# A hybrid decoder step: first two DeltaNet inverses merged among the last projection blocks, the chunk recurrence on plain keys, GpSimd left with gathers

**Profile.** One profiled execution on the slowest core, in us unless ns is written; L12 is line 12 of the kernel. 1 busy time (PEld: TensorE's weight loads), 2 busy tenths in 40 slices (PEclk: granted clock), 3 DMA queues, 4 the chain that ended last, 5 costly groups with the idle time before them and its releaser, 6 DMA issues.

```text
span 506.0 us, 8594 instructions; the slowest of 8 cores (497.0 to 506.0 us)
## 1 busy us (share of the span) xinstructions
PE 476.0 (94%) x3612; PEld 461.2 (91%) x3612; DVE 206.8 (41%) x440; ACT 145.1 (29%) x319; POOL 103.1 (20%) x98
## 2 busy tenths in 40 slices
PE   0899999999989999999999999969899999999996
PEld 0689999999989999999999899959899999999996
DVE  1796875664743089294303254723232000000003
ACT  1964644544554522031210331212111000000001
POOL 4000200000002871111025582448600000000000
PEclk9999999999999999999999997979999999999999
DMA  8704823101583821100718841549999999990001
GB/s 221 244 1 147 285 79 92 52 15 43 158 285 105 203 85 43 41 2 15 165 31 233 222 152 53 144 147 305 362 306 336 336 320 337 338 345 3 1 1 43
DMA packets 57192, 79.65 MB, mean 157 GB/s; under 512 B 15922, under 2 KB 41666, under 8 KB 56770
## 3 DMA queue, kind: packets, MB, share of 16 engines
q1 hardware_dynamic: 55618, 74.89, 47.3%
q0 software_dynamic: 1536, 4.21, 3.0%
HBM read 70.13 MB, written 8.97 MB: 156 GB/s over the span
## 4 chain that ended last, share of the span: by engine, by line
PE 89%; DMA 4%; DVE 2%; ACT 1%; another core or an unknown queue 1%; issue 1%; SPq 0%; DVEq 0%; ACTq 0%
PE PS L1749 11%; PE PS L1754 11%; PE PS L1588 11%; PE PS L1593 11%; PE PS L1589 11%; PE PS L1541 3%; PE PS L1686 3%; DMA lt_d<-lt_t 2%; PE PS L1671 2%; PE PS L1580 2%; DMA x_all<-xT 2%; PE PS L1452 2%; PE PS L1647 2%; PE PS L1622 2%; PE PS L1550 1%; PE PS L1481 1%
## 5 line engine op out<-in xcount | busy, mean ns | idle before, releaser
L1588 PE MATMUL PS<-act_hi,hi_a 128*128 128x342 f32 x360 | 116.0, 326 | 0.7 <-issue 0.7
L1589 PE MATMUL PS<-act_lo,hi_a 128*128 128x342 f32 x360 | 113.5, 320 | 0.0
L1589 PEld LDWEIGHTS PS<-act_lo,hi_a 128*128 128x128 f32 x360 | 68.0, 189 | 0.7 <-issue 0.5
L1588 PEld LDWEIGHTS PS<-act_hi,hi_a 128*128 128x128 f32 x360 | 68.0, 189 | 0.5 <-issue 0.2
L1593 PE MATMUL PS<-act_hi,lo_a 128*128 128x342 f32 x360 | 64.2, 320 | 0.0
L1749 PE MATMUL PS<-a_t,raw_c 128*128 128x130 f32 x512 | 59.1, 275 | 0.0
L1754 PE MATMUL PS<-u_t,raw_c 128*128 128x130 f32 x512 | 58.8, 275 | 0.0
L1593 PEld LDWEIGHTS PS<-act_hi,lo_a 128*128 128x128 f32 x360 | 58.3, 189 | 0.0
L1749 PEld LDWEIGHTS PS<-a_t,raw_c 128*128 128x128 f32 x512 | 58.2, 190 | 0.0
L1754 PEld LDWEIGHTS PS<-u_t,raw_c 128*128 128x128 f32 x512 | 58.0, 191 | 0.0
L445 POOL TENSOR_TENSOR lo_a<-raw_a,hi_a 128x1024 fp32r<-128x1024 f32 x8 | 19.2, 2398 | 165.9 <-ACT hi_a L785 165.9
(11 more groups left out here) (308 smaller groups left out, 738.9 us busy)
## 6 DMA issues: line engine op xcount, KB each, us to landing
raw_c<-wup SPq DMA_DIRECT2D x32, 512.0 KB, 13.5
raw_c<-wdn SPq DMA_DIRECT2D x32, 512.0 KB, 13.7
raw_a<-win SPq DMA_DIRECT2D x19, 512.0 KB, 5.1
x_all<-xT SPq DMA_DIRECT2D x3, 1368.0 KB, 15.1
wo_t<-wo SPq DMA_DIRECT2D x8, 512.0 KB, 10.3
ahead_b<-win SPq DMA_DIRECT2D x6, 512.0 KB, 10.0
kn_d<-nat SPq DMA_DIRECT2D x4, 512.0 KB, 3.9
bv_d<-nat SPq DMA_DIRECT2D x4, 512.0 KB, 5.2
```

Of the source, the lines that this page charges most:

```text
L1588: pe.matmul(out, hi[:, k, :], act_hi[:, g, k], start=(k == 0), stop=False)
L1589: pe.matmul(out, hi[:, k, :], act_lo[:, g, k], start=False, stop=False)
```

**Starting point.**

| what | value |
|---|---|
| median of 3 runs | 507.28 us (505.36 to 512.01) |
| profiled execution, its own time | 507.75 us |
| span of its slowest core (core 7) | 506.0 us; the other cores 497.0 to 503.0 us |
| TensorE busy | 476.0 us, 94% of the span |
| VectorE, ScalarE, GpSimd busy | 206.8, 145.1, 103.1 us |
| chain that ended last | 89% TensorE, 4% DMA, 2% VectorE, 1% ScalarE |
| MLP matmuls (two lines, 512 each) | 11% of the chain each |
| last projection matmul ends | 279.35 us |
| DeltaNet loop and first half of the output projection | 279.35 to about 371 us |
| 20th slice of 40 (240 to 253 us) | DMA engines busy 0.7, 165 GB/s |
| 350 to 400 us | DMA engines full, 317 to 358 GB/s; TensorE busy 80 of 80 us from 400 to 480 us |

**Reference program.**

```python
def gdn_chunked(q, k, v, g, beta, s0):
    ...
    decay = jnp.exp(jnp.where(incl, gc[..., :, None] - gc[..., None, :], -jnp.inf))
    kk = jnp.einsum('bhnid,bhnjd->bhnij', k, k)
    a = jnp.eye(C, dtype=jnp.float32) + jnp.where(strict, bt[..., :, None] * kk * decay, 0.0)
    rhs = jnp.concatenate([v * bt[..., None], k * (bt * jnp.exp(gc))[..., None]], axis=-1)
    sol = lax.linalg.triangular_solve(a, rhs, left_side=True, lower=True, unit_diagonal=True)
    u, w = sol[..., :DV_B], sol[..., DV_B:]
    ...
    def step(S, xs):
        u_n, w_n, qk_n, qg_n, kg_n, gl_n = xs
        v_new = u_n - jnp.einsum('bhcd,bhde->bhce', w_n, S)
        o = jnp.einsum('bhcd,bhde->bhce', qg_n, S) + jnp.einsum('bhcs,bhse->bhce', qk_n, v_new)
        S = S * gl_n[..., None, None] + jnp.einsum('bhcd,bhce->bhde', kg_n, v_new)
        return S, o
```

```python
def fox_attend(q, k, v, dq, dk, q_pos, k_pos):
    s = jnp.einsum('bqhd,bkhd->bhqk', q, k).astype(jnp.float32) * (HD_A ** -0.5)
    bias = jnp.swapaxes(dq, 1, 2)[:, :, :, None] - jnp.swapaxes(dk, 1, 2)[:, :, None, :]
    causal = k_pos[None, :] <= q_pos[:, None]
    s = jnp.where(causal, s + bias, -jnp.inf)
    p = jax.nn.softmax(s, axis=-1)
    return jnp.einsum('bhqk,bkhd->bqhd', p.astype(v.dtype), v)
```

**Patch.** The merges of the inverses of chunks 0 and 1 become four side tasks (y5, z5, y6, z6) in blocks 25 to 28 of the projection. For this the inversion on VectorE and the exchange of its result by DMA begin two blocks (the inversion: one block) earlier. The loop over pairs then merges only chunks 2 to 7. The recurrence no longer forms w and u. It multiplies the plain keys with the state (ks), takes VectorE's scaled difference from beta times v, and applies one matrix (mt, the inverse times the scaled keys) to it. The y5 matmuls write 128 columns where 64 are used, and z5 nearly so; the transposed half of z5 shrinks to 64 rows and 32 columns. ScalarE scales the keys, VectorE makes the page scores, one page at a time, and the weighted sum of the cached values is 8 matmuls of 512 columns and 4 small ones. GpSimd only gathers. MLP weights have 2 early buffers where there were 9.

```diff
+    (24, 0): ("qk", 1), (24, 2): ("pt", 1), (25, 0): ("av", 1), (25, 1): ("y5", 0), (25, 2): ("pv", 1),
+    (26, 0): ("qk", 2), (26, 1): ("z5", 0), (26, 2): ("pt", 2), (27, 0): ("av", 2), (27, 1): ("y6", 0), (27, 2): ("pv", 2),
+    (28, 0): ("qk", 3), (28, 1): ("z6", 0), (28, 2): ("pt", 3),
 }
 
 AUX_G = {
     (0, 0): ("av", 3), (0, 1): ("pv", 3), (0, 2): ("ot", 0), (0, 3): ("qb", 0), (0, 4): ("dec7", 0),
     (1, 0): ("bias", 0), (1, 1): ("pred", 0), (1, 2): ("outer", 0), (1, 3): ("qk7", 0), (1, 4): ("so", 0),
     (2, 2): ("mxt", 0), (2, 3): ("mall", 0), (2, 5): ("psum", 0),
-    (4, 2): ("spv", 0),
+    (3, 5): ("spv", 0), (4, 0): ("pt7", 0), (4, 1): ("spc", 0),
 }
+SCORES = [(0, 3), (0, 4), (0, 5), (1, 0), (1, 1), (1, 3), (1, 4), (1, 5)]
...
+        slot_at = [NAT_PLACE + 4096 * i for i in range(2)]
         EARLY = len(slot_at)
-        slot_at += [ACT_AT + 4096 * i for i in range(12)] + [X_AT + 4096 * i for i in range(4)] + [XT_AT + 4096 * i for i in range(4)]
+        slot_at += [ACT_AT + 4096 * i for i in range(6)] + [CK_AT + 4096 * i for i in range(4)]
+        BEHIND_KEYS = len(slot_at)
+        slot_at += [RING_A + 16384 + 4096 * i for i in range(3)] + [ACT_AT + 24576]
+        BEHIND_CHUNKS = len(slot_at)
+        slot_at += [ACT_AT + 4096 * i for i in range(7, 12)] + [X_AT + 4096 * i for i in range(4)] + [XT_AT + 4096 * i for i in range(4)]
...
-                if n == 20:
+                if n == 18:
...
-                if n == 26:
+                if n == 24:
...
+            def load_wo(k0, k1):
+
+                for k in range(k0, k1):
+                    sp.dma_start(wo_t[k][:, :], wo[k]).then_inc(wo_in, 16)
+
+            load_wo(0, 3)
+            load_chunk(4)
+            for t in range(6, NT):
+                load_triangles(t)
+            load_chunk(5)
+            load_wo(3, 6)
+            load_chunk(6)
+            load_chunk(7)
+            load_wo(6, KT)
             sp.wait_ge(aux_taken, taken(("outer", 0)))
             sp.dma_start(sssm_o, SS[:, :, :]).then_inc(out_done, 16)
 
             sp.wait_ge(aux_taken, taken(("so", 0)))
             sp.wait_ge(qg_ready, 1)
             sp.dma_start(xo_t[:, :, :], xT[2][:, :, own_cols(NO)]).then_inc(xo_in, 16)
-            for j in range(3, 7):
+            sp.wait_ge(prod_ready, NPG)
+            for j in range(EARLY):
                 load_mlp(j)
 
-            sp.wait_ge(prod_ready, 1)
-            for j in range(7, EARLY):
+
+            sp.wait_ge(x6_ready, NT - 2)
+            sp.wait_ge(kg_ready, NT)
+            sp.wait_ge(vn_ready, NT - 1)
+            for j in range(EARLY, BEHIND_KEYS):
                 load_mlp(j)
-
-
-            sp.wait_ge(x6_ready, NT)
-            sp.wait_ge(rk_ready, NT)
-            sp.wait_ge(kg_ready, NT)
-            sp.wait_ge(u_made, NT)
-            for j in range(EARLY, EARLY + 6):
+            sp.wait_ge(aux_taken, taken(("spv", 0)))
+            for j in range(BEHIND_KEYS, BEHIND_CHUNKS):
                 load_mlp(j)
             sp.wait_ge(s_ready, NT)
             sp.dma_start(ssm_o, ST[:, :, :]).then_inc(out_done, 16)
 
             sp.wait_ge(s_made, NT)
-            for j in range(EARLY + 6, len(STREAM)):
+            for j in range(BEHIND_CHUNKS, len(STREAM)):
...
-            for t in (*Y5, *Y6):
+            for t in Y5:
                 pool.memset(t[:, :, :], 0.0).then_inc(y_zero, 1)
             pool.memset(OT[:, :, SC:NO], 0.0).then_inc(y_zero, 1)
 
...
             for j in range(NPG):
-                last = pool.tensor_tensor(pages[:, j, :], pages[:, j, :], qb[:, :], ALU.mult)
...
+                if j % 2:
+                    pool.wait_ge(vn_ready, j // 2 + 1)
+                else:
+                    pool.wait_ge(s_ready, j // 2 + 1)
+                pool.indirect_dma_start(out=value_page(j), out_offset=None, in_=cache_v,
+                                        in_offset=bass.IndirectOffsetOnAxis(ap=idx[:, j:j + 1], axis=0)).then_inc(vpage_in, 16)
...
+                if name == "z5":
+                    for s in range(2):
+                        z5 = PS[:, 6, 256 * s:256 * s + 256].rearrange("p (h b w) -> p h b w", h=H, b=2)
+                        z5t = PS[64:128, 7, 128 * s:128 * s + 128].rearrange("p (h w) -> p h w", h=H)
+                        hs = slice(s * H, (s + 1) * H)
+                        for dst, src in ((X4[32:64, hs, 0:32], z5[32:64, :, 0, :]), (X4[96:128, hs, 64:96], z5[96:128, :, 1, :]),
+                                         (XT4[64:96, hs, 96:128], z5t[0:32])):
+                            last = act.activation(dst, src, ACT.Copy, scale=-1.0)
+                    last.then_inc(aux_taken, 1)
...
+            def scaled_keys(c):
+                act.wait_ge(g_in[c % 4], chunk_in(c))
                 if c >= 2:
-                    act.wait_ge(u_made, c - 1)
-                act.activation(WT[c % 2][:, :, :], heads(4), ACT.Copy, scale=-1.0).then_inc(wt_ready, 1)
+                    act.wait_ge(mt_made, c - 1)
+                for h in range(H):
+                    last = act.activation(KG[c % 2][:, h, :], kn_g[:, c % 4, h, :], ACT.Copy, scale=kgs[:, c, h:h + 1])
+                last.then_inc(kg_ready, 1)
+
+            def copy_mt(c):
+                act.wait_ge(mt_made, c + 1)
+                if c >= 2:
+                    act.wait_ge(s_made, c - 1)
+                act.activation(MT[c % 2][:, :, :], heads(4), ACT.Copy).then_inc(mt_ready, 1)
 
             for p in range(NT // 2 + 1):
                 c0 = 2 * p
                 for stage in range(6):
                     if p and stage == 1:
-                        negative_wt(c0 - 1)
-                    if p < NT // 2:
+                        copy_mt(c0 - 1)
+                    if p == 0 and stage == 3:
+                        scaled_keys(0)
+                        copy_mt(0)
+                        scaled_keys(1)
+                    if 0 < p < NT // 2:
                         if stage == 2:
                             for c in (c0, c0 + 1):
                                 corrected(c, z5_made, x5_ready, x5_parts(c))
                         if stage == 4:
                             for c in (c0, c0 + 1):
                                 corrected(c, z6_made, x6_ready, x6_parts(c))
+                            scaled_keys(c0)
                         if stage == 5:
-                            negative_wt(c0)
+                            copy_mt(c0)
+                            scaled_keys(c0 + 1)
...
+            def page_score(j):
+
+                if j == 0:
+                    dve.wait_ge(aux_taken, taken(("qb", 0)))
+                    dve.wait_ge(kpage_in, 16 * NPG)
+                dve.tensor_tensor(pages[:, j, :], pages[:, j, :], qb[:, :], ALU.mult).then_inc(prod_ready, 1)
+                dve.wait_ge(prod_ready, j + 1)
+                dve.tensor_reduce(pp[:, j, :], pages[:, j, :].rearrange("p (h d) -> p h d", h=H), AX.X, ALU.add).then_inc(score_ready, 1)
...
-                    if 22 <= n < 26 and g == 0:
-                        invert(8 * (n - 22), min(8 * (n - 21), SUB - 1))
-                if n == 21:
+                    if 21 <= n < 24 and g == 0:
+                        invert(*((0, 11), (11, 21), (21, SUB - 1))[n - 21])
...
-                dve.tensor_copy(VN[c % 2][:, :, :], heads(5)).then_inc(vn_ready, 1)
+                for h in range(H):
+                    last = dve.scalar_tensor_tensor(VN[c % 2][:, h, :], heads(5)[:, h, :], eN[:, c, 8 + h:9 + h], bv_g[:, c % 4, h, :],
+                                                    ALU.mult, ALU.subtract)
+                last.then_inc(vn_ready, 1)
...
+                if name == "pt7":
+                    pe.wait_ge(x6_ready, NT - 2)
+                    pe.wait_ge(aux_taken, taken(("qk7", 0)))
+                    for h in range(H):
+                        last = pe.matmul(heads(7)[:, h, :], X4[:, (NT - 1) * H + h, :], QKT[:, h, :], start=True, stop=True)
...
-                    pe.wait_ge(pv_added, 2)
+                    pe.wait_ge(sp_ready, 1)
+                    pe.wait_ge(vpage_in, 16 * NPG)
+                    for j in range(NPG):
+                        last = pe.matmul(PS[0:H, 7, :], pp[:, j, :], value_page(j), start=(j == 0), stop=(j == NPG - 1))
+                if name == "spc":
+                    pe.wait_ge(aux_taken, taken(("spv", 0)))
                     for h in range(H):
-                        for j in range(2):
-                            last = pe.matmul(PS[:, 7, h:h + 1], pages[:, j, h * P:(h + 1) * P], ones[:, 0:1], start=(j == 0), stop=(j == 1))
+                        last = pe.matmul(PS[:, 7, h:h + 1], sample_rows[:, chunk(h)], ident[0:H, h:h + 1], start=True, stop=True)
...
             def y5(c):
                 b = 2 * (c % 2)
-                if c < 2:
-                    pe.wait_ge(lt_first, 32)
-                else:
-                    pe.wait_ge(tri_g[c % 4], 32 if c >= 6 else 16)
-                    pe.wait_ge(x6_ready, c - 1)
```

(133 more changed lines are left out.)

121 lines of the change are left out of this document (48 added, 73 removed), and 2 rows, old and new, of the table AUX.

**Estimate beforehand.** TensorE was taken to bound the kernel from the last projection to the output projection, about 92 us. Sum: 507 - 3 (net matmuls) - 7 (gather wait) + 7 (new waits in the loop) = 504 us, range 496 to 512.

**Outcome.** New time over old: 1.041, so slower.

The changed kernel takes 528.48 us (median of 4 runs, 526.56 to 531.64) where the kernel before takes 506.48 us; the ratio is 1.041, 95% interval 1.036 to 1.047. Executions in which one die ran at a lower clock than the other, and was slower for it, are left out of every median and ratio here. The spans of the eight cores are 510.9 to 524.8 us, against 497.0 to 506.0 us before.

The account below looks back on a forecast made before the run.

Parts of the forecast that it names:

- moving the merges costs nothing: Projection: the merges of chunks 0 and 1 only move into it, TensorE bounding there too; no cost in the sum.
- a second stretch of low clock: First pair of the loop: another stretch at low clock, worth up to 3 us.
- the +7 of the sum: Time added in the loop in 507 - 3 - 7 + 7 = 504 us.
- the 5 and the 2 us of waits: Loop: 5 us open in the first pair without its merges, 2 us for the longer new-value step in the last pairs.
- the wait of 5.74 us around the gathers: GpSimd's gathers: this wait and the low clock beside it cost core 7 some 7 us and may go.
- y5 of two chunks with 128 columns: Value of a chunk: one set of four full fp32 products, 0.89 us, where it took two; 7.1 us saved.
- The small half of z5: Narrowed transposed half of z5: should cost 0.53 us, like the small merges.
- the 512-column products: Cached values: 8 matmuls at 0.86 us, 6.9 us, in place of 1.68 us.
- the narrower z5: Transposed half of z5, narrowed: saves 0.3 x 8 = 2.5 us.
- 3 us of net work: TensorE's matmuls, removed against added: about 3 us less.
- 7 us of wait: Gain if the wait around GpSimd's gathers and its low clock go; the slowest core can gain less.
- The rival that was named: Uncovered first pair: clock falls twice, page scores delay the next pair's merges, 5.74 us wait stays elsewhere; 512 us, no own chance.

**Why the prediction was wrong.**

The prediction said 504 us with a range of 496 to 512 us and 5% for slower by over 2%. The kernel took 528.5 us against 506.5 us. Two parts of the move into the projection make the loss, about half each; the rewrite of the recurrence makes none of it. Two steps of the prediction failed: it gave the earlier inversion no price, and it held that moving the merges costs nothing.

**Main cause, first half: the early inversion.** With only the inversion and its exchange moved earlier, the old kernel took 516.6 and 518.0 us in place of 507.8 us. Put on top of the rewritten recurrence, with the merges left in the loop, it took 517.35 us in place of 508.2 us. The first 11 steps of the inversion, in block 21, stand in VectorE's program ahead of the query scaling and of the key copy, and they begin only when the triangles have landed: VectorE waited 8.0 us for them on core 0 of the changed kernel, then needed 12.5 us for the steps. TensorE waited 5.5 us for the copied keys there before the score product of block 22, and ran at half clock for 6.8 us from 186.1 us on. The prediction did not price this step at all; the inversion's new place stands in its account of the change, and nothing of it in the sum. That VectorE was busy for only 41% of the span says nothing of the stretch in which the new work stands in front of what TensorE needs next. With those 11 steps left out of the changed kernel that wait was gone and the kernel took 523.3 us: 5.2 us less. The rest of this half was not taken apart further: the later steps still made the key copy before block 24 late, and that kernel's slowest core had the wait in block 28 told below.

**Main cause, second half: the merges moved out of waits into a full stretch.** The move of the merges (y5, z5, y6 and z6 of chunks 0 and 1), with the inversion early in both, took the time from 517.35 to 528.5 us. The prediction said that the merges of chunks 0 and 1 "only move into the projection, which TensorE bounds too". The projection did grow by their 6.7 us. The loop did not shrink by them: its median core took 104.8 us in place of 101.4 us. The merges had filled waits of TensorE. From the last projection to the first state product TensorE stood idle for 1.3 us before (core 7), for 2.4 us in the kernel with the merges put back (core 1) and for 7.5 us after (core 0), where the prediction set 5 us, and that thinner stretch lost clock. At full clock the loop without them would be some 1 to 4 us shorter, an estimate from its cores' times and low clock; the median core lost more than that to the clock.

**The low clock was too small in the sum.** Up to 3 us were named for a second stretch of low clock, and none of them stands in the +7 of the sum, which is the 5 and the 2 us of waits. The median core spent 20.5 us of the loop at half clock, 10.2 us with the merges put back. In the kernel with six extra products in the first pair, two cores that ran the same instructions, one with 23.9 us at half clock in the loop and one with none, took 107.3 and 96.7 us: 0.44 us lost for each. So the added 10.3 us cost some 4.5 us in the loop, an estimate, and the stall near 184 us costs its own stretch of low clock. In the changed kernel every fall in the loop came behind a stretch in which TensorE stood idle in pieces; the six extra products in those gaps halved the time at half clock on the median core. They did not shorten the kernel (527.5 us): in its profiled execution the slowest core was the one with the 23.9 us.

**On two cores a third wait came in.** VectorE stands still for 8.1 to 8.3 us before the maximum of the last score product on cores 5 and 7, in the old kernel as well, where it cost TensorE nothing: two groups of the projection lay between. Now z6 stands in between and shares the banks, so TensorE waited 2.9 us and lost clock, and block 28 took 16.6 us on core 5 in place of 11.1 us. Core 5 is the slowest. No run took this wait alone away.

**Slowest core against slowest core** (7 before, 5 after) the span grew by 18.8 us: 1.8 us up to the score product of block 22, 4.8 us from there to that of block 24, 12.2 us to the last projection (the merges and the third wait). The loop took 104.0 us on both: the wait of 5.74 us around the gathers is gone, as the prediction hoped, and what the change put into the loop, the first pair's waits, low clock and the longer products of the cached values, took as much.

**What was right, and what of it fell short.** y5 of two chunks with 128 columns took 1.79 us, 0.89 us for each chunk as forecast. The small half of z5 took 0.58 us (0.53 forecast), the 512-column products 7.00 us (6.9 forecast). But the full set right behind the small half took 1.04 us where it had taken 0.89 us, and the state product behind the second one 1.09 us where it had taken 0.95 us. z5 of two chunks with the state product went from 4.46 to 4.13 us and y5 from 1.73 to 1.79 us, so the narrower z5 saved some 1.1 us over four pairs, an estimate, where 2.5 us stood in the sum. The MLP kept its 123.0 us with 2 early buffers in place of 9. The waits of up to 5.8 us that VectorE had in the loop on cores 4 to 7, which the profile puts to another core or an unknown queue, are gone. None of this reached the time: with merges and inversion both put back the kernel took 508.2 us, ratio 1.002 (0.998 to 1.006), where the prediction took off 3 us of net work and 7 us of wait. From the second state product to the sixth that loop did lose 3.9 us (34.9 to 31.0), but from there to the MLP it grew by 5.9 us (31.8 to 37.7), about what the cached values cost more (7.0 less 1.7 us).

**The rival that was named** put the loss at 512 us: clock falling twice, page scores holding up the merges of the next pair, and the 5.74 us wait still there. The clock part was the right direction, far too small; the wait was gone. Beginning the page scores later and scaling the keys earlier shortened the first pair by 4.2 us, and the kernel by about 2 us (526.15 us), less than the intervals can tell apart; they are a share of the waits, not the cause.

**What stays open.** The early inversion was switched on in both kernels and cost 9.5 and 9.1 us; the move of the merges was switched only with the inversion early (11.1 us). The two add up to the loss within 2 us, and the split is known to a few us. Not settled: what holds VectorE for some 8 us before the last score maximum on two or three cores of each kernel; and why shorter loops on the median core (100.7 and 101.4 us in place of 104.8 us) moved the slowest core by only 1 to 2 us.

**What to carry to other kernels.**

Work that fills waits is nearly free where it stands; moved into a stretch where the bounding engine is full it costs its whole length, and the place it leaves gives little of it back and can lose clock. Before work is moved earlier on an engine off the chain, read from the timeline what stands behind it in that engine's order and who waits for that, and when its own input lands: a busy share over the span does not show it. Price each new stall of TensorE with the low clock behind it, and look at the slowest core, not at the median.

**What the runs showed of the hardware.**

An inversion step of VectorE with two inputs in SBUF, 0.3 to 0.4 us elsewhere, took 2.38 us in the changed kernel while GpSimd's subtraction ran, and another 2.41 us beside the next one. The first timeline is VectorE's, the second GpSimd's, both of core 0:

```profile
176.19 2.38 DVE L1151 TENSOR_TENSOR Xb<-Xb,Tb 128x135 f32<-128x135 f32 x1
178.61 0.32 DVE L1149 TENSOR_TENSOR Tb<-Lb,Xb 128x156 f32<-128x156 f32 x1
...
182.10 2.41 DVE L1151 TENSOR_TENSOR Xb<-Xb,Tb 128x220 f32<-128x220 f32 x1
```

```profile
175.98 2.43 POOL L457 TENSOR_TENSOR lo_a<-raw_a,hi_a 128x1024 fp32r<-128x1024 f32 x1
178.36 3.52 POOL L709 MEMSET X<- 128x4096 f32 x1
181.85 2.41 POOL L457 TENSOR_TENSOR lo_a<-raw_a,hi_a 128x1024 fp32r<-128x1024 f32 x1
```

The long steps end 0.2 to 0.3 us behind GpSimd's subtractions, and beside the 3.52 us fill the steps keep their 0.3 us. The Trainium skill, "SBUF — State Buffer", section "SBUF: two separate sides", says that VectorE and GpSimd share one port pair as an exclusive lock, that the later one fully blocks, and that VectorE's operations with two SBUF inputs meet it only against a GpSimd operation that reads SBUF; these rows agree. Some 4 us of the 12.5 us of block 21's steps are this, an estimate from the two long steps.

A set of four full fp32 products right behind a set of products on a quarter of the array (64x64) took longer than elsewhere: 1.04 us behind the small half of z5 in place of 0.89 us, and 1.09 us in place of 0.95 us for the state product. The old kernel has it too: the same set (L1656) took 0.89 us behind a full set and 1.09 us right behind the 64x64 products of y6.

Also unexpected: a wait of VectorE before the last score maximum, 6.5 us once and else 8.1 to 8.3 us, put by the profile to another core or an unknown queue, on two or three cores of every kernel here, while GpSimd issues the gathers of the key pages.
